# Raw rows into the products, the root of their mean square applied to the results, and the first half of the rows transposed early

**Profile.** One profiled execution on the slowest core, in us unless ns is written; L12 is line 12 of the kernel. 1 busy time (PEld: TensorE's weight loads), 2 busy tenths in 40 slices (PEclk: granted clock), 3 DMA queues, 4 the chain that ended last, 5 costly groups with the idle time before them and its releaser, 6 DMA issues.

```text
span 1514.2 us, 29334 instructions
## 1 busy us (share of the span) xinstructions
PE 1437.5 (95%) x9846; PEld 1279.8 (85%) x9846; DVE 853.6 (56%) x1843; ACT 854.4 (56%) x1412; POOL 775.4 (51%) x349
## 2 busy tenths in 40 slices
PE   6898999998999999879999999999998999999996
PEld 5776999876898877669999999999997888878885
DVE  4354453002356354431599915999997666655555
ACT  5365554345764444544566666888885555445543
POOL 6755688876565421568699987676660000000000
PEclk9998999999999999999999999999999999999998
DMA  4533455564343321445455565656666767766662
GB/s 164 177 127 117 146 184 183 194 194 139 121 146 110 116 69 43 139 150 183 141 166 188 161 205 168 198 181 194 183 195 223 247 227 249 230 219 192 192 194 82
DMA packets 74921, 255.07 MB, mean 168 GB/s; under 512 B 8425, under 2 KB 8809, under 8 KB 74602
## 3 DMA queue, kind: packets, MB, share of 16 engines
q1 hardware_dynamic: 63904, 231.76, 47.5%
q10 hardware_dynamic: 10954, 22.43, 4.4%
HBM read 243.67 MB, written 10.49 MB: 168 GB/s over the span
## 4 chain that ended last, share of the span: by engine, by line
PE 41%; issue 30%; POOL 27%; DVE 1%; POOLq 1%; ACT 0%; ACTq 0%; DVEq 0%
PE PS L933 39%; POOL WL L387 26%; PE PS L1415 2%; POOLq L391 0%; POOLq L386 0%; DVE H L2147 0%; DVE XS L1974 0%; POOL sel L341 0%; POOL mask_m L341 0%; POOL mask_r L341 0%; DVE hot_j L2073 0%; DVE H L1989 0%; DVEq L114 0%; ACT HS L788 0%; POOL blk L341 0%
## 5 line engine op out<-in xcount | busy, mean ns | idle before, releaser
L387 POOL TENSOR_TENSOR WL<-RAW,WH 128x1024 fp32r<-128x1024 f32 x310 | 762.4, 2471 | 355.5 <-ACT WH L407 278.1
L933 PE MATMUL PS<-XH,WH 128*128 128x256 f32 x1648 | 471.5, 286 | 4.3 <-ACT SC L775 2.0
L933 PE MATMUL PS<-XL,WH 128*128 128x256 f32 x1648 | 467.6, 284 | 0.0
L933 PE MATMUL PS<-XH,WL 128*128 128x256 f32 x1648 | 467.3, 284 | 0.0
L836 ACT CAST WH<-RAW 128x1024 fp32r<-128x1024 f32 x252 | 264.9, 1052 | 247.1 <-PE PS L933 231.0
L933 PEld LDWEIGHTS PS<-XH,WH 128*128 128x128 f32 x1648 | 317.7, 193 | 11.2 <-issue 8.0
L933 PEld LDWEIGHTS PS<-XL,WH 128*128 128x128 f32 x1648 | 317.6, 193 | 0.2 <-issue 0.2
L933 PEld LDWEIGHTS PS<-XH,WL 128*128 128x128 f32 x1648 | 317.5, 193 | 0.0
L407 ACT CAST WH<-RAW 128x1024 fp32r<-128x1024 f32 x186 | 193.8, 1050 | 147.3 <-PE PS L933 139.6
L933 PE MATMUL PS<-WH,CH 128*128 128x512 f32 x512 | 200.2, 391 | 7.4 <-DVE CL L2102 7.4
L2124 DVE TENSOR_TENSOR WL<-RAW,WH 128x1024 fp32r<-128x1024 f32 x128 | 156.4, 1222 | 82.8 <-ACT WH L836 82.8
(11 more groups left out here) (387 smaller groups left out, 1844.6 us busy)
## 6 DMA issues: line engine op xcount, KB each, us to landing
RAW<-weights SPq DMA_DIRECT2D x438, 512.0 KB, 3.6
gates_rest<-stage ACTq DMA_DIRECT2D x32, 256.0 KB, 4.5
stage<-gates_rest ACTq DMA_DIRECT2D x32, 256.0 KB, 4.6
H<-x SPq DMA_DIRECT2D x2, 512.0 KB, 4.6
LG<-rows ACTq DMA_DIRECT2D x2, 512.0 KB, 5.3
LB<-rows ACTq DMA_DIRECT2D x2, 512.0 KB, 7.2
x<-H ACTq DMA_DIRECT2D x1, 1024.0 KB, 5.2
H<-x ACTq DMA_DIRECT2D x1, 1024.0 KB, 4.9
```

Of the source, the lines that this page charges most:

```text
L387: nc.gpsimd.tensor_tensor(WL[:, slot, :], RAW[:, slot, :], plain(WH[:, slot, :]), ALU.subtract).then_inc(w_lo, 1)
L933: last = mm(dst, a, b, start=start and k == 0, stop=stop and k == len(pairs) - 1)
```

**Starting point.**

| | before |
|---|---|
| median of 3 runs | 1511.46 us (1510.03 to 1516.32) |
| the profiled execution | 1516.14 us, span 1514.2 us |
| PE busy | 1437.5 us (95%) |
| PEld (weight load) busy | 1279.8 us (85%) |
| DVE busy | 853.6 us (56%) |
| ACT busy | 854.4 us (56%) |
| POOL busy | 775.4 us (51%) |

**Task.**

```python
def rmsnorm(x, gain):
    y = x * lax.rsqrt(jnp.mean(jnp.square(x), axis=-1, keepdims=True) + EPS)
    return y * gain

# first block
xn = rmsnorm(h, norm_mix)
q, k, v, o, g = split(xn @ mlstm_w_in)              # 512, 512, 1024, 1024, 16 columns
h = h + (mlstm scan of q, k, v, g, both ways, normed by head, times sigmoid(o)) @ mlstm_w_out
h = h + square(relu(rmsnorm(h, norm_mlp) @ mlp_w1)) @ mlp_w2        # 4096 wide
gate = sigmoid(rmsnorm(h, norm_ple) @ ple_gate_w + ple_gate_b)
h = h + gate * (p @ ple_w)
x1 = rmsnorm(h, norm_final)

# second block
u = x1 @ w_in     # forgetting attention, RWKV (14 chunks of 128, each with a token shift), gates
...               # merged, layer norm, then PEER: top-16 keys, 16384 experts as two tables
```

**Change tried.** Before, the rows were scaled by the reciprocal root of their mean square ahead of the transposes. Now the raw rows H are transposed and multiplied with the gain alone, and the reciprocal root is applied to the results. Where a result has rows on partitions, it is a scale by partition (v, the sigmoids of o and of the gates, the embedding gate, the attention's values). Where a result is transposed, PE turns the roots into a row on all partitions (roots_as_row), DVE copies it to RB, and DVE multiplies each result with RB as it evacuates it (q/k, the gate rows, w1 together with the relu, the second block's chunks and head rows). The bias of the embedding gate is added by DVE, no longer by a product.

The first half of the rows' columns is transposed by PE behind an item of the projection before, while its second half is still under way, and up to three items of the next projection are begun on their first four chunks. Sums of squares follow beside that. POOL makes only the constants needed first ahead of the weights; the others come after item 19. ACT loads some parameters later, and the w1 stage has relu on DVE and the square on ACT, where it was the other way round. The final norm of H is written during the second block's first items.

Cut to its core:

```diff
@@ POOL
-            nc.gpsimd.memset(ones_row[:, :], 1.0).then_inc(sem("ident_ready"), 1)
+            nc.gpsimd.memset(eps_c[:, 1:2], GN_EPS).then_inc(sem("consts_ready"), 1)
...
+            early = (FIRST["o"] + 4) // RING
+            for n in range(early * RING):
+                split_low(n, n % RING)
+
+            link(nc.gpsimd.memset(plain(sel8[:, :, :]), 1.0))
...
-            with pool.Fori(0, full) as i:
+            with pool.Fori(early, full) as i:
@@ ACT
-            sumsq(0, lambda g, t: act.wait_ge(sem(f"x_landed{g}"), 16))
-            root(ST[:, 16:18], ST[:, 16:18], 1)
...
-            evac_high(T_MIX, "norm_mix")
+            evac_high(T_MIX, "norm_mix", first)
+            feed(-RING + 1)
+            evac_high(T_MIX, "norm_mix", second)
+            feed(-RING + 2)
+            sumsq(0, 1, lambda t: act.wait_ge(sem("x_landed1"), 16))
+            root(ST[:, 16:18], ST[:, 16:18], 1)
             feed(0)
...
+            feed(FIRST["mix_out"] + 5)
+            sumsq(1, 0, lambda t: act.wait_ge(sem("h_half"), 1))
+            evac_high(T_MLP, "norm_mlp", first)
             feed(FIRST["mix_out"] + 7)
-            sumsq(1, lambda g, t: act.wait_ge(sem("h_half"), 1 + g))
+            sumsq(1, 1, lambda t: act.wait_ge(sem("h_half"), 2))
+            evac_high(T_MLP, "norm_mlp", second)
             root(ST[:, 18:20], ST[:, 18:20], 5)
-            evac_high(T_MLP, "norm_mlp")
...
-                A(RT[:, m % 4, :], PS[:, 4 + m % 4, 0:S], ACT.Relu).then_inc(sem("relu_ready"), 1)
+                A(ZF[:, m % 4, :], RT[:, m % 4, :], ACT.Square).then_inc(sem("zf_ready"), 1)
...
-                A(Z[:, m % 4, 1:S + 1], PS[:, 4 + m % 3, 0:S], ACT.Copy, scale=col("mu", m)).then_inc(sem("z_ready"), 1)
+                A(Z[:, m % 4, 1:S + 1], Q[:, m % 3, :], ACT.Copy, scale=col("mu", m)).then_inc(sem("z_ready"), 1)
@@ PE
+            def roots_as_row(r, bank):
+
+                pe.wait_ge(sem("rs_ready"), r + 1)
+                for t in range(NT):
+                    k = 16 + 2 * r + t
+                    last = mm(PS[:, bank, t * P:(t + 1) * P], ST[:, k:k + 1].broadcast_to([P, P]), ident[:, :],
+                              start=True, stop=True)
+                last.then_inc(sem("row_mm"), 1)
...
-            transposed_halves(T_MIX, XS, "xs_ready", 1)
-            wait("xl_ready", 8)
-            wait("gwl_ready", 1)
+            transposes(T_MIX, H, "x_landed0", 16, chunks=first)
+            transposes(T_MIX, H, "x_landed1", 16, chunks=second)
...
                 if m == 1:
+                    roots_as_row(0, 0)
+                if m == 3:
                     wait("grow_ready", 1)
...
-            transposed_halves(T_MLP, XS, "xs_ready", 6)
+            form_a(FIRST["mix_out"], 2, 4, YH, YL, bank=lambda g: 2 - 2 * g,
+                   free=lambda g: wait("fin_done", 8) if g else wait("o_out", 3), ready=mixed_ready,
+                   behind=lambda g, i: transposes(T_MLP, H, "h_half", 1, first) if (g, i) == (1, 1) else None)
...
+            parts(w1_items[:2], w1_place, first, T_MLP)
+            transposes(T_MLP, H, "h_half", 2, second)
+            parts(w1_items[2:], w1_place, first, T_MLP)
+            parts(w1_items, w1_place, second, T_MLP)
+            roots_as_row(1, 1)
...
-            transposed_halves(T_X1, H, "x1_ready", 1)
+            parts(x1_items, x1_place, first, T_X1)
+            transposes(T_X1, H, "h_half", 8, second)
+            parts(x1_items[:1], x1_place, second, T_X1)
+            roots_as_row(3, 1)
+            parts(x1_items[1:], x1_place, second, T_X1)
@@ DVE
-            for m in range(4):
-                qk_copy(m)
+            qk_copy(2)
             wait("g_act", 3)
...
+                qk_copy(3 + d)
...
-            normed(1)
-            low_half(T_MLP, "norm_mlp")
+            add_to_h(FIRST["mix_out"], 4, half="h_half", bank=lambda g: 2 - 2 * g, groups=[0])
+            low_half(T_MLP, "norm_mlp", first)
+            add_to_h(FIRST["mix_out"], 4, half="h_half", bank=lambda g: 2 - 2 * g, groups=[1])
+            low_half(T_MLP, "norm_mlp", second)
+            root_mean(1)
+            root_row(1, 2, 1)
...
-                V.tensor_tensor(ZF[:, m % 4, :], RT[:, m % 4, :], RT[:, m % 4, :], ALU.mult).then_inc(
-                    sem("zf_ready"), 1)
+                V.scalar_tensor_tensor(RT[:, m % 4, :], PS[:, w1_bank(m), 0:S], 0.0, RB[:, :], ALU.max,
+                                       ALU.mult).then_inc(sem("relu_ready"), 1)
...
+            def rescale(m):
+
+                used(FIRST["rwkv"] + m)
+                wait("sh_ready", m - 2)
+                V.tensor_tensor(Q[:, m % 3, :], PS[:, second_bank(m), 0:S], RB[:, :], ALU.mult).then_inc(
+                    sem("rescaled"), 1)
...
+            def head_rows(m):
+
+                used(FIRST["fox_qk"] + m)
+                V.tensor_tensor(fqk[:, m, :], PS[:, second_bank(RW_CHUNKS + m), 0:S], RB[:, :], ALU.mult).then_inc(
+                    sem("fqk_out"), 1)
```

More of the change, by code:

```diff
@@ L440, in root_table, with sumsq, evac_high @@
                 A(ST[:, 127:128], ST[:, 127:128], ACT.Sqrt)
[L442 to L452, removed]
+            def sumsq(r, g, tile_ready):
+                k = slice(g * 512, (g + 1) * 512)
+                for t in range(NT):
+                    tile_ready(t)
+                    at_ = 8 * g + 2 * r + t
+                    last = A(XS[:, t, k], H[:, t, k], ACT.Square, accum_out=ST[:, at_:at_ + 1])
+                last.then_inc(sem("ss_ready"), 1)
+            def evac_high(r, gain, chunks=range(KC), dst=XH):
                 for c in chunks:
@@ L523, in _ @@
             for t in range(NT):
[L524 removed]
+                last = A(og[:, t, 0:512], og[:, t, 0:512], ACT.Sigmoid, scale=ST[:, 16 + t:17 + t])
             last.then_inc(sem("o_out"), 1)
@@ L529, in _ @@
             for t in range(NT):
-                last = A(og[:, t, 512:1024], PS[:, 2 + t, :], ACT.Sigmoid)
+                last = A(og[:, t, 512:1024], PS[:, 2 + t, :], ACT.Sigmoid, scale=ST[:, 16 + t:17 + t])
             last.then_inc(sem("o_out"), 1)
             head_root(slice(2, 3), 3)
-            evac_high(T_HEADS, "head_norm", range(4))
+            evac_high(T_HEADS, "head_norm", first, YH)
             feed(FIRST["mix_out"])
@@ L920, in transposes @@
                         last.then_inc(sem("tr_ready"), 1)
-            def transposed_halves(r, src, name, value):
-                for g in range(2):
-                    transposes(r, src, name, value + g, chunks=range(4 * g, 4 * g + 4))
+            first, second = range(4), range(4, KC)
+            def roots_as_row(r, bank):
+                pe.wait_ge(sem("rs_ready"), r + 1)
+                for t in range(NT):
+                    k = 16 + 2 * r + t
+                    last = mm(PS[:, bank, t * P:(t + 1) * P], ST[:, k:k + 1].broadcast_to([P, P]), ident[:, :],
+                              start=True, stop=True)
+                last.then_inc(sem("row_mm"), 1)
             def activations(r):
@@ L934, in split, with form_a @@
                 return last
-            def form_a(first, groups, per_group, xh, xl, bank=lambda g: 2 * (g % 2), free=None, seed=None, ready=None):
+            def form_a(first, groups, per_group, xh, xl, bank=lambda g: 2 * (g % 2), free=None, ready=None, behind=None):
                 n = first
@@ L954, in form_a, with item_b, form_b @@
                                 last = split([(h, wh), (h, wl), (l, wh)], PS[:, bank(g) + t, :],
-                                             k == 0 and not seed, k == 2 * per_group - 1)
+                                             k == 0, k == 2 * per_group - 1)
                         last.then_inc(w_used, 1)
                         n += 1
-            def form_b(first, count, place, free, ready=None):
-                for m in range(count):
-                    n = first + m
-                    free(m)
[L964 to L971, removed]
+                        if behind:
+                            behind(g, i)
+            def item_b(n, dst, chunks=range(KC), ready=None):
+                pe.wait_ge(w_lo, n + 1)
+                for k in chunks:
+                    if ready:
+                        ready(k // 2 * 2 + 1)
+                    wh, wl = WH[:, n % RING, k * P:(k + 1) * P], WL[:, n % RING, k * P:(k + 1) * P]
+                    last = split([(wh, XH[:, k, :]), (wh, XL[:, k, :]), (wl, XH[:, k, :])], dst, k == 0, k == KC - 1)
+                if k == KC - 1:
+                    last.then_inc(w_used, 1)
+            def form_b(first, count, place, free, ready=None, start=0):
+                for m in range(start, count):
+                    free(m)
+                    item_b(first + m, place(m), ready=ready if m == 0 else None)
             def wait(name, value):
@@ L1090, in _ @@
             last.then_inc(sem("ptr_ready"), 1)
-            form_b(FIRST["w1"], 32, lambda m: PS[:, 4 + m % 4, 0:S], lambda m: wait("relu_ready", m - 3),
```

(120 more changed lines are left out.)

194 lines of the change are left out of this document (110 added, 84 removed).

**After the run.** The edit hardly moved the run time (-0.36%).

| | before | after |
|---|---|---|
| median | 1511.33 us (20 runs) | 1507.45 us (20 runs) |
| ratio, 95% interval | | 0.9964 (0.9949 to 0.9979) |
| the profiled execution | 1516.14 us, span 1514.2 us | 1512.58 us, span 1510.8 us |
| PE busy | 1437.5 us (95%) | 1435.4 us (95%) |
| DVE busy | 853.6 us (56%) | 888.8 us (59%) |

The change is worth 3.9 us by the medians, where 21 us were forecast. (The ratio is not formed from the two medians, so it differs a little, here with 0.36% against 0.26%.) PE's busy time hardly moved, and DVE has 35 us more to do.

A forecast was written before the change was run, and what follows sets the result against it. PE, busy 95% of the span, was taken to set the time through its standstills at normalisations and the lower clock after them. Sum: 8.5 + 5 + 5.5 + 4 - 2 = 21 us, so 1490 us, range 1479 to 1502.

The forecast's parts named there:

- The step that failed: New DVE work: 14 rescalings and 8 head rows at about 0.42 us, 9 us on an engine with slack; 2 us may reach PE.
- The rival: Second block: each of 22 products waits about 1.5 us for its rescaling on DVE, 33 us, ending at 1523 us; slower: 0.05.
- The start: Kernel start: first weight product near 12.7 us, 5 to 6 us earlier, plus 3 us from the gate chain; 8.5 us.
- The gate chain: At the start, holding the last q/k copies on DVE: starts earlier with two copies no longer ahead; 3 us more.
- The MLP's input and the embedding gate: Waits for scaled rows before these two stages, 6.1 us; the early half covers about 5 us.
- The second block's input: Wait at the second block's input, 7.3 us; the early half covers about 5.5 us.
- The clock: Behind the gaps, clock granted at 0.66 and 0.72 for 10 us, some 3 us lost each; 4 of 6 us regained.

**Why the prediction was wrong.**

The direction was right, the size was not: 21 us forecast, 3.9 us measured, and the 1507.45 us lie above the range of 1479 to 1502 us. In the two profiles the change did win a lead of 21.4 us (the time before minus the time after at which PE ends the same weight item), by the end of the second block's third chunk, and the second block took 14.8 us of that back within the next 65 us.

**The main cause.** In the second block DVE multiplies each chunk with the row of roots as it comes out of PSUM, and this multiplication of the next chunk was put at the head of the step of the present one. DVE works in program order, so it stands there until PE has finished the next chunk, while work that PE will need soon (the norms of the keys, then the key directions) lies behind it. PE then stands for that work: 7.6 us of standing in 64 us, against 1.2 us in the same work before, and a granted clock of 0.87 against 1.00, at which the same products took another 7.7 us. Moved behind the work of the step before from the ninth chunk on, with not one instruction less, the multiplication let the kernel end at 1502.83 us against 1508.87 us on the same chip. A bare wait at that place, added to the kernel before without any of the change, took it from 1507.86 to 1524.63 us, though its profile shows only 5.4 us of that in this stretch. The multiplications themselves, left out with the wait kept and the shifts back on PSUM, were worth only 1.6 us in the time (7.6 us of lead in the profile). With the look-ahead and the multiplications both left out, the kernel ended 7.9 us below the changed one, and of 20.7 us of lead it lost 1.5 us in the stretch where the changed kernel lost 14.5 us.

**The step that failed** is the price of the new work on DVE, the multiplications with the row of roots: "9 us on an engine with slack; 2 us may reach PE". The work was sized about right, and what its amount costs in time (1.6 to 1.8 us) is about what was said. What was not asked is where in DVE's order it stands and what it waits for. DVE was busy for 22 of 50 us in that stretch before, which is slack by share, but an engine's idle share says nothing of a wait that is put ahead of work on which another engine depends. The cost on this side was 14.8 us in the profile and, by what leaving it out brings back, 7.9 us in the time, not 2.

**The rival** of the prediction had each of the second block's 22 products wait for its own multiplication on DVE, 33 us in all. The stage was the right one, the mechanism only half: the products hardly waited for their own multiplications (0.5 us, once). It was the side products for the keys, and the transposes by token behind them, that waited.

**The start**, forecast at 8.5 us, gave 5.4 us at the end of v. The transposes did begin at 5.20 us, but the first weight product came at 16.00 us, not at 12.7 us: the gates' products ahead of it took 0.41 us each, where before they took 0.28 us. PE was still 9.0 us ahead at the third weight item. Then it waited 6.8 us for the fifth, because ACT's rounding of that item stands in ACT's program behind the wait for the gate rows and two table loads, which ends only at 33.6 us. Before, PE came to the fifth item late enough not to feel this. The gate chain, from whose earlier start 3 us were expected, began no earlier (27.4 us, before 27.0 us); what was gained there is a wait of 4.6 us at v, as ACT now rounds the first items of v ahead of the chain's last step. With two more items rounded ahead of the wait for the gate rows, the fifth item was done at 31.7 in place of 41.9 us, and v 5.8 us earlier; with the second block's multiplications moved as well, the same edit brought 1502.77 us to 1497.42 us on one chip. In the time this is a second cause, nearly as large as the first.

**The MLP's input and the embedding gate**, forecast together at 5 us and a share of the regained clock, gave 8.7 us (the lead went from 5.9 to 14.7 us), but not where it was expected. At the MLP it was 1.4 us. The wait for the scaled rows went, and the first three items of w1 ran early on their first half; but PE then stood 4.0 us for the weights of the fourth: its slot was free at 141.5 us, and ACT, which rounds the weights in its program order, came to it only at 152.65 us, behind a copy that waits for PE's work after those three items. It is the start's pattern again; no run isolates it. At w2, within which part of the next transposes now stands, 0.9 us were given back. At the embedding and its gate it was 8.2 us, most of it from a term that the sum left out: the bias products that the change takes off PE took 4.0 us, and the clock in that stage rose from 0.88 to 1.00, an estimate of 3.5 us. No run isolates this either.

**The second block's input**, forecast at 5.5 us and a share of the clock, gave 6.8 us (from 14.7 to 21.4 us): the wait of 7.3 us and the dip behind it are gone. So the gains came out near their sum (23 us forecast, 21.4 us in the profiles) by luck: the start and the MLP gave less than was said, and the bias products, which were not counted, made up for it.

**The clock** was counted only on the side of the gains, as dips that vanish. New waits made new dips in the second block, and there they cost somewhat more than the waits that made them.

What stays open: of the 14.8 us, the order explains 6.0 us in the time and 9.2 us in the profile (14.5 against 5.3 us); the amount of work 1.6 to 1.8 us in the time, and 3.8 us (5.3 against 1.5 us) to 7.6 us (14.5 against 6.9 us) in the profile. One profile is one execution, so which of the two sizes is nearer is not shown. The 3 us lost from the third head row to the end of the gates are lost in nearly the same size without multiplications (2.9 us), so they do not belong to this cause; no run isolates theirs. Nor does the cause account for the whole miss: even the kernel without look-ahead and multiplications ended 9.8 us below before on its chip, and the one with the multiplications moved and the two items rounded earlier 10.4 us below, not 21 us.

**What to carry to other kernels.**

When work moves to an engine with slack, write down what the new instruction waits for and which waited-for work it now stands ahead of: an instruction that looks one step ahead belongs behind the work of its own step. When a stage is made to begin earlier, look for the next engine whose program order assumed the later time, as ACT's did here. And count the clock on both sides: here 6.4 us of new standing of TensorE came with products that were 7.7 us slower in all.

**What the hardware showed unexpectedly.**

The shifts (DVE's token shift of each chunk of the second block) became slow when their source moved from PSUM to SBUF. All instructions on the tile SH, first lines of before, then of after (duration min/median/max in ns):

```profile
L1735 DVE SCALAR_TENSOR_TENSOR SH<-PS,ST,Z x14: 459/484/485, 388.9 to 434.5; 128x256 f32<-128x256 f32 x14
```

```profile
L1805 DVE SCALAR_TENSOR_TENSOR SH<-Q,ST,Z x14: 472/770/2281, 371.6 to 426.8; 128x256 f32<-128x256 f32 x14
```

With one tensor from PSUM and one from SBUF, all 14 took 459 to 485 ns; with both from SBUF up to 2281 ns, close to the 2486 ns that one of POOL's subtractions takes on the mean. The Trainium skill, "SBUF — State Buffer", section "Who interferes with whom", says that a DVE instruction with two SBUF inputs contends with a GpSimd instruction that reads SBUF; the trace agrees with that. Each of the seven shifts that took over 1 us began while a subtraction of POOL was under way and ended 0.3 us after it, and before, 12 of the 14 shifts also began during one and none was slow. Here it was not the main cost: with only the multiplications moved, the shifts were as slow (466 to 2284 ns) and the kernel ended 6.0 us earlier.
